# Page compressor by three half-width products with summed groups, and a state-space layer that steps two tokens at a time

**Profile.** The page is one execution under the profiler, slowest core; times in us unless marked ns, Lnnn a source line. Parts: engine busy times, 40 slices in busy tenths (PEclk is TensorE's granted clock), DMA queues, the critical chain, the costliest instruction groups (busy, mean ns, idle before and its releaser), DMA issues.

```text
span 1073.2 us, 20363 instructions
## 1 busy us (share of the span) xinstructions
PE 1016.0 (95%) x7952; PEld 839.3 (78%) x7952; DVE 628.9 (59%) x1211; ACT 209.1 (19%) x533; POOL 381.0 (36%) x425
## 2 busy tenths in 40 slices
PE   6899999999999999999999999999687999999995
PEld 5666666666777999999996777645576999999995
DVE  3737877643116987776444324588306697787454
ACT  3421000001323110111003132277303110111000
POOL 0614866663004665552000003342301565555000
PEclk9999999999999999999999999989898999999998
DMA  8916443431242566774445625557943344444441
GB/s 323 382 64 220 154 129 121 137 105 52 84 160 77 211 224 237 265 317 153 157 153 216 235 80 158 168 155 262 406 162 118 118 158 153 147 149 149 153 155 45
DMA packets 46989, 185.42 MB, mean 173 GB/s; under 512 B 6705, under 2 KB 28466, under 8 KB 32690
## 3 DMA queue, kind: packets, MB, share of 16 engines
q1 hardware_dynamic: 42098, 158.99, 41.9%
q0 software_dynamic: 4224, 18.88, 4.9%
q10 hardware_dynamic: 576, 6.29, 1.6%
HBM read 180.36 MB, written 10.02 MB: 177 GB/s over the span
## 4 chain that ended last, share of the span: by engine, by line
PE 84%; DVE 7%; DMA 3%; issue 2%; POOL 2%; ACT 1%; DVEq 0%; SPq 0%; POOLq 0%
PE banks L767 39%; PE banks L731 15%; PE banks L525 15%; PE banks L552 3%; DMA slabs<-in_slcv,value_rows 2%; PE banks L700 1%; DVE rstd L1749 1%; POOL projected L1627 1%; DMA slabs<-in_wfi 1%; PE banks L1143 1%; PE banks L1111 1%; PE banks L598 1%; PE banks L713 1%; PE banks L1100 1%; PE banks L936 1%
## 5 line engine op out<-in xcount | busy, mean ns | idle before, releaser
L731 PE MATMUL banks<-arena,phase 128*128 128x384 f32 x512 | 170.6, 490 | 0.0
L731 PEld LDWEIGHTS banks<-arena,phase 128*128 128x128 f32 x512 | 95.6, 190 | 63.3 <-issue 0.2
L1775 DVE TENSOR_TENSOR phase<-slabs 128x1024 f32<-128x1024 f32 x66 | 80.7, 1223 | 103.2 <-PE banks L767 54.2
L1643 POOL TENSOR_TENSOR projected<-projected,rstd 128x288 f32<-128x288 f32 x44 | 72.6, 1650 | 118.4 <-DVE projected L1823 118.4
L525 PE MATMUL banks<-normed,slabs 128*128 128x288 f32 (+1 forms) x416 | 109.4, 415 | 1.2 <-ACT normed L1300 1.2
L767 PE MATMUL banks<-normed,slabs 128*128 128x144 f32 x704 | 97.5, 290 | 6.4 <-ACT normed L1300 5.4
L767 PE MATMUL banks<-normed,phase 128*128 128x144 f32 x704 | 98.7, 288 | 0.1
L767 PE MATMUL banks<-projected,phase 128*128 128x144 f32 x704 | 95.8, 287 | 2.3 <-DVE phase L1778 1.5
L767 PEld LDWEIGHTS banks<-normed,slabs 128*128 128x128 f32 x704 | 91.7, 193 | 8.0 <-issue 8.0
L525 PEld LDWEIGHTS banks<-normed,slabs 128*128 128x128 f32 (+1 forms) x416 | 76.5, 190 | 26.8 <-ACT normed L1300 3.2
L767 PEld LDWEIGHTS banks<-projected,phase 128*128 128x128 f32 x704 | 90.1, 190 | 3.5 <-DVE phase L1778 1.9
(11 more groups left out here) (333 smaller groups left out, 1703.0 us busy)
## 6 DMA issues: line engine op xcount, KB each, us to landing
slabs<-in_wfi SPq DMA_DIRECT2D x44, 1024.0 KB, 4.7
slabs<-in_w SPq DMA_DIRECT2D x24, 1024.0 KB, 4.9
arena<-in_cmp SPq DMA_DIRECT2D x128, 192.0 KB, 2.8
slabs<-in_wfo SPq DMA_DIRECT2D x22, 1024.0 KB, 4.8
arena<-in_slck POOLq DMA_DIRECT2D x64, 96.0 KB, 3.3
arena<-in_slck SPq DMA_DIRECT2D x64, 96.0 KB, 3.5
out_win_old<-in_winold SPq DMA_DIRECT2D x8, 762.0 KB, 6.3
arena<-in_wink SPq DMA_DIRECT2D x4, 768.0 KB, 6.4
```

What stands on the lines that cost most here:

```text
L731: ins = nc.tensor.matmul(out.rearrange("p h (g s) -> p h g s", s=8), W1S[:, c, a, j, :], PG[b % 2][:, :, c * 8 + j, :, :].rearrange("p g h ...
L1643: ch.step(tt(up, up, RST[:, :], ALU.mult))
L1775: ch.step(tt(out[:, 0:1024].rearrange("p (s n) -> p s n", s=2), raw[:, 1024:1536].unsqueeze(1).to_broadcast([P, 2, 512]), raw[:, 0:1024].r ...
```

**Old kernel.**

- median of 3 runs: 1073.77 us (1071.6 to 1074.8)
- profiled execution: 1074.89 us, span 1073.2 us
- busy: PE, VectorE, GpSimd, ScalarE: 1016.0 (95%), 628.9 (59%), 381.0 (36%), 209.1 us (19%)
- chain that ended last: PE 84%, VectorE 7%, DMA 3%, GpSimd 2%
- the compressor's matmuls (L731): 15% of that chain, from 73.0 to 330.5 us

**Task.**

```python
def cmp_subblock_proj(kv, w1):                    # groups of 16 tokens, each times both halves of w1
    sub = kv.reshape(B, T // 16, 16, 3, 2, 64)
    w = w1.reshape(2, 16, 2, 64, 128)
    return jnp.einsum('bnjhce,ajcef->bnhacf', sub, w)

def cmp_tokens(proj, pe, w1, b1, w2):             # neighbours n and n+1 share a hidden row
    bias = jnp.einsum('jce,jcef->cf', pe, w1) + b1
    hid = proj[:, :-1, :, 0] + proj[:, 1:, :, 1] + bias
    return jnp.einsum('bnhcf,cfe->bnhce', jax.nn.gelu(hid), w2)

def s5_ssm(u, h0, ...):
    # h[t] = abar * h[t-1] + bbar @ u[t]  (complex),   y[t] = Re(c @ h[t]) + d * u[t]
    y = jax.nn.gelu(y)
    return y * jax.nn.sigmoid(y @ w_glu + b_glu), h[:, -1]
```

**Change tried.** From the third block on, the groups are split into even and odd. With weights A (a group as the later neighbour) and B (as the earlier one), P takes the even groups with one half of the weights, Q the odd ones with the other, and R takes the sums (even + odd groups) with the sum of both weights; the even hidden rows are R - P - Q, the odd ones Q + P shifted by one. Each is eight products of 192 columns. VectorE makes the group sums (`page_sums`) and, once, the weight sums, and combines the hidden rows; ScalarE copies P and Q out of PSUM and applies the activation afterwards. The first two blocks take four half-width products. The state-space layer becomes 6 units of 4 state tiles: the two tokens of a step enter one state update (inputs of the earlier one through a matrix already turned once), so a scan has 144 columns for 288 tokens, as two prompt segments of 64 steps and the samples; outputs of the later token come from the new state, those of the earlier one from the former state and a direct matrix. Two transposed matrix sets and the direct matrix are made first.

```diff
-S5_ORDER = [OCT * o + 4 * k + q for o in range(NO) for q in range(4) for k in range(2)]
-N_UNIT = NO * NSEG + NO
+S5_ORDER = list(range(SC))
+N_UNIT = 6
+TD = T // 2
+OUTPUTS_AT = {4: 0, 5: 1, 7: 2, 9: 3, 11: 4, 13: 5}
...
-PG = [AR[:, 6144 * s:6144 * s + 6144].rearrange("p (g c h s) -> p g c h s", g=NPG, c=16, h=H) for s in range(2)]
+PG = [AR[:, 6144 * s:6144 * s + 6144].rearrange("p (g c n) -> p g c n", g=NPG, c=4) for s in range(2)]
 BT = [HID[:, 4800 + 768 * r:5568 + 768 * r].rearrange("p (c n) -> p c n", n=P) for r in range(2)]
+BT2 = [XT[:, 768 * r:768 * r + 768].rearrange("p (c n) -> p c n", n=P) for r in range(2)]
+BX2 = [HID[:, 768 * r:768 * r + 768].rearrange("p (c j) -> p c j", j=32) for r in range(3)]
+CM2 = [W_[:, 4608 + 768 * r:5376 + 768 * r].rearrange("p (c j) -> p c j", j=32) for r in range(2)]
+K0 = M_[:, 0:192].rearrange("p (k j) -> p k j", j=32)
+HS = XT[:, 1536:1920].rearrange("p (r c b) -> p r c b", r=2, c=SC)
+XS = [HID[:, a:a + 1536].rearrange("p (g n) -> p g n", g=NPG) for a in (1536, 0)]
+WS0 = [Z_[:, a:a + 512].rearrange("p (j f) -> p j f", j=4) for a in (6 * T, 4224)]
+WS1 = [HID[:, a:a + 512].rearrange("p (j f) -> p j f", j=4) for a in (3072, 3584)]
+SPQ = HID[:, 4096:4480].rearrange("p (x h k) -> p x h k", x=2, h=H)
...
-S5W = [Hn_[:, 1024 * r:1024 * r + 1024] for r in range(2)]
-S5H = [XT[:, 1024 * r:1024 * r + 1024] for r in range(2)]
-S5G = M_[:, 512:1536]
+S5W = [Hn_[:, 1152 * r:1152 * r + 1152] for r in range(2)]
+S5H = [W_[:, 1152 * r:1152 * r + 1152] for r in range(2)]
+S5E = [W_[:, 2304 + 1152 * r:3456 + 1152 * r] for r in range(2)]
+S5G = M_[:, 512:1664]
...
+    def s5_turned_blocks():
+        pe.wait_ge(bx2_done, 2)
+        for r in range(2):
+            v = BX2[r].rearrange("p (k q) j -> p k (q j)", q=4)
+            for part in range(2):
+                key = ("bt2", r, part)
+                b = 2 * r + part
+                banks.fill(pe, key, b)
+                for k in range(4 * part, min(4 * part + 4, 6)):
+                    ins = nc.tensor.transpose(BK[b][:, P * (k % 4):P * (k % 4) + P], v[:, k, :], ident)
+                banks.filled(ins, key)
+    def s5_direct():
+        pe.wait_ge(cm_done, 1)
+        banks.fill(pe, "k0", 7)
+        for k in range(6):
+            for r in range(2):
+                for q in range(4):
+                    ins = nc.tensor.matmul(BK[7][32 * q:32 * q + 32, 32 * k:32 * k + 32], BX[r][:, 4 * k + q, :],
+                                           CM[r][:, 4 * k + q, :], start=(r == 0), stop=(r == 1))
+        banks.filled(ins, "k0")
...
+    def s5_in(m):
+        if m:
+            pe.wait_ge(bu_free, m)
+        for r in range(2):
+            for j, side in enumerate((BT2, BT)):
                 for q in range(4):
-                    at_ = (2 * r + k) * width
-                    ins = nc.tensor.matmul(BK[q][:, at_:at_ + width], BT[r][32 * q:32 * q + 32, 2 * o + k, :],
-                                           Z[32 * q:32 * q + 32, 2 * o + k, t0:t0 + width], start=True, stop=True)
+                    ins = nc.tensor.matmul(BK[q][:, TD * r:TD * r + TD], side[r][32 * q:32 * q + 32, m, :],
+                                           Z[32 * q:32 * q + 32, m, j:T:2], start=(j == 0), stop=(j == 1))
         ins.then_inc(bu_full, 1)
...
+    def s5_y(m):
+        pe.wait_ge(e_done, m + 1)
+        if m == 0:
+            banks.wait_given(pe, "k0")
+        if m:
+            pe.wait_ge(y_free, m)
+        former, states = (x[m % 2].rearrange("p (r q n) -> p r q n", r=2, q=4) for x in (S5E, S5H))
+        for q in range(4):
+            nc.tensor.matmul(BK[4][32 * q:32 * q + 32, 0:TD], K0[32 * q:32 * q + 32, m, :], Z[32 * q:32 * q + 32, m, 0:T:2],
+                             start=True, stop=False)
+        for r in range(2):
+            for q in range(4):
+                nc.tensor.matmul(BK[4][32 * q:32 * q + 32, 0:TD], CM2[r][:, 4 * m + q, :], former[:, r, q, :],
+                                 start=False, stop=(r == 1))
+        for r in range(2):
+            for q in range(4):
+                ins = nc.tensor.matmul(BK[4][32 * q:32 * q + 32, TD:T], CM[r][:, 4 * m + q, :], states[:, r, q, :],
+                                       start=(r == 0), stop=(r == 1))
         ins.then_inc(y_full, 1)
...
+    def rows_of(out, first):
+        return out[:, :, first:first + 64].rearrange("p h (g s) -> p h g s", s=4)
+    def compress_plain(blk, between=lambda i: None):
+        key = ("hc", 0, blk)
+        banks.fill(pe, key, 5 + blk)
+        if blk == 0:
+            pe.wait_ge(page_loaded[0], 16 * NPG)
+        even = BK[5 + blk][:, 0:192].rearrange("p (h n) -> p h n", n=64)
+        odd = BK[5 + blk][:, 192:387].rearrange("p (h n) -> p h n", n=65)
+        for i in range(16):
             a, j = i // 8, i % 8
             if i:
                 between(i)
...
+            nc.tensor.matmul(rows_of(even, 0), W1S[:, blk, a, j, :], by_pos(page_part(blk, a), j), start=(i == 0),
+                             stop=(i == 15), skip_group_check=True)
+            ins = nc.tensor.matmul(rows_of(odd, 1 - a), W1S[:, blk, a, j, :], by_pos(page_part(blk, 1 - a), j), start=False,
+                                   stop=(i == 15), skip_group_check=True)
+        banks.filled(ins, key)
+    def compress_product(blk, x):
+        c = blk % 2
+        b = (5 if blk < 2 * B - 1 else 6) + (x == "R")
+        key = ("hr" if x == "R" else "hx", blk)
+        if x != "Q":
+            banks.fill(pe, key, b)
+        if x == "P" and c == 0:
+            pe.wait_ge(page_loaded[(blk // 2) % 2], 16 * NPG * (blk // 4 + 1))
+        if x == "R" and blk < 4:
+            pe.wait_ge(ws_done, 2)
+        to = 192 if x == "Q" else 0
+        out = BK[b][:, to:to + 192].rearrange("p (h n) -> p h n", n=64)
+        for j in range(8):
+            if x == "R":
+                if j % 4 == 0:
+                    pe.wait_ge(xs_done, 2 * (blk - 2) + j // 4 + 1)
+                side, rows = (WS1 if c else WS0)[j // 4][:, j % 4, :], XS[c]
+            else:
+                side, rows = W1S[:, c, 1 if x == "P" else 0, j, :], page_part(blk, 0 if x == "P" else 1)
+            ins = nc.tensor.matmul(rows_of(out, 0), side, by_pos(rows, j), start=(j == 0 and x != "Q"), stop=(j == 7),
+                                   skip_group_check=True)
+        if x != "P":
             banks.filled(ins, key)
...
-    compress(0, 0, between=beside_first)
+    compress_plain(0, between=beside_first)
     for r in range(2):
         for part in range(2):
             banks.wait_given(pe, ("bt", r, part))
...
     for key in (("ms", 0, 4), ("ms", 0, 3), ("mto", 0), ("mo", 0, 2)):
         banks.wait_given(pe, key)
     pe.wait_ge(smat_loaded, 32)
+    def beside_second(i):
+        if i == 8:
+            s5_turned_blocks()
+            s5_direct()
+    compress_plain(1, between=beside_second)
+    compress_k(0)
+    for r in range(2):
+        for part in range(2):
+            banks.wait_given(pe, ("bt2", r, part))
     s5_in(0)
-    def beside_block(blk, i):
-        if i == 8 and blk == 1:
-            s5_in(1)
-    for blk in range(1, 2 * B):
+    for blk in range(2, 2 * B):
         b, c = blk // 2, blk % 2
-        compress(b, c, between=lambda i: beside_block(blk, i), products=range(8 if blk == 2 * B - 1 else 16))
-        if c == 0 and b:
+        compress_product(blk, "P")
+        if blk < 2 * B - 1:
+            compress_product(blk, "Q")
+        if c == 0:
             compress_v(b - 1)
-        if c == 1:
+        else:
             compress_k(b)
-        for n in outputs_beside(blk - 1):
-            s5_y(n)
-        if blk + 1 < N_UNIT:
-            s5_in(blk + 1)
+        if blk in OUTPUTS_AT:
+            s5_y(OUTPUTS_AT[blk])
+        if c == 0 and blk // 2 < N_UNIT:
+            s5_in(blk // 2)
+        if blk < 2 * B - 1:
+            compress_product(blk, "R")
...
-    compress(B - 1, 1, products=range(8, 16))
+    compress_product(2 * B - 1, "Q")
+    compress_product(2 * B - 1, "R")
...
+        if norm == 2:
+            last_hidden(0)
...
+    def hidden_rows(c):
+        return HCMP[c].rearrange("p (h n) -> p h n", h=H)
+    def hidden_plain(blk):
+        key = ("hc", 0, blk)
         banks.take(act, key)
-        src = BK[5 + c][:, 0:387].rearrange("p (h n) -> p h n", n=129)[:, :, 1:1 + NCMP]
-        if b:
-            banks.take(act, ("ck" if c == 0 else "cv", b - 1))
-        banks.give(A(HCMP[c].rearrange("p (h n) -> p h n", h=H), src, ACT.Gelu_apprx_tanh, bias=CB[:, c:c + 1]), key)
+        even = BK[5 + blk][:, 0:192].rearrange("p (h n) -> p h n", n=64)
+        odd = BK[5 + blk][:, 192:387].rearrange("p (h n) -> p h n", n=65)
+        A(hidden_rows(blk)[:, :, 0:NCMP:2], even, ACT.Gelu_apprx_tanh, bias=CB[:, blk:blk + 1])
+        banks.give(A(hidden_rows(blk)[:, :, 1:NCMP:2], odd[:, :, 1:64], ACT.Gelu_apprx_tanh, bias=CB[:, blk:blk + 1]), key)
+    def copy_products(blk):
+        key = ("hx", blk)
+        banks.take(act, key)
+        if blk > 2:
```

(244 more changed lines are left out.)

149 lines of the change are left out of this document (27 added, 122 removed).

**Outcome.** Change in run time: -3.4%.

The median fell from 1074.28 to 1038.49 us (1037.13 to 1039.24), ratio 0.9663 with a 95% interval of 0.9645 to 0.9682. The profiled execution has a span of 1036.3 us.

A forecast was written before the change was run, and what follows sets the result against it. The prediction took TensorE to bound the stage between 95 and 204 us. TensorE loses about 34 us and waits with the longer start add 5 us: 1073.8 - 34 + 5 = 1045 us, range 1034 to 1063.

The forecast's parts named there:

- TensorE bounds the stage: Between 95 and 204 us TensorE is busy nearly every microsecond at full clock; work leaving it shortens the end unless VectorE takes its place.
- Compressor: Compressor matmuls on TensorE: a block falls from 10.7 to 8.5 us; 14 blocks save 29 us, the first two cost 1.5 more.
- State-space layer: State-space matmuls on TensorE: inputs save about 9 us, outputs keep their time, turned and direct matrices add some 3 us.
- Waits and the longer start: Next inputs delayed by the first unit after the page sums, and a longer chain of small steps at the start: 5 us added.
- VectorE just keeps up: For a pair of compressor blocks, VectorE needs an estimated 18 us beside TensorE's 20 us, so it should just keep up.
- The way to slower: VectorE, disturbed by GpSimd, needs some 27 us per pair over five pairs, TensorE waits: about 1080 us; chance of slower 0.05.

**Why the prediction was right, and which term was mis-sized.**

The forecast was 1045 us (1034 to 1063), reached by taking 34 us from TensorE and adding 5 us of waits. In the table "three products" is the compressor with P, Q and R, "two-token steps" the state-space layer in 6 units, and "group sums" VectorE's sums of even and odd groups. Each ratio is to runs of the kernel before in the same rounds (their medians were 1073.13 to 1074.28 us).

| kernel | us | ratio to before (95%) | gated product starts at |
|---|---|---|---|
| before | 1074.28 | | 275.46 |
| three products and two-token steps (the change) | 1038.49 | 0.9663 (0.9645 to 0.9682) | 240.85 |
| two-token steps alone | 1074.19 | 1.0013 (0.9999 to 1.0027) | 271.15 |
| three products alone | 1095.97 | 1.0227 (1.0202 to 1.0251) | 294.86 |
| three products alone, third one earlier | 1080.29 | 1.0062 (1.0045 to 1.008) | 279.78 |
| three products alone, no group sums | 1054.26 | 0.9818 (0.9786 to 0.985) | 253.19 |
| the change, no group sums | 1035.51 | 0.9661 (0.9631 to 0.9691) | 238.06 |
| the change, group sums twice | 1059.9 | 0.9895 (0.9869 to 0.9921) | 261.29 |

**The main cause.** Three half-width products take 8.00 us of TensorE per block in place of 10.42 us, 34 us over 14 blocks, and that is nearly all that the change gains. It is gained only because the two-token state-space layer makes the room for it on VectorE. With the state-space layer of before, group sums and 15 scan units keep VectorE busy 25.79 of 26 us in the better of two orders, and the kernel is 0.6 or 2.3% slower than before; with the group sums left out there it takes 1054.26 us, 1.8% less than before. With the 6 longer units VectorE needs 17 to 18 us of a pair's 20.1 us, and TensorE sets the pace. Neither half pays alone over the whole kernel: +0.13% (interval across zero) and +0.6% or more; together -3.4%. Up to the start of the gated product the two-token steps alone gain 4.3 us, the three products alone lose 4.3 us in the better order, and both together gain 34.6 us. For the half with the three products this holds for the two orders of work that were tried.

**TensorE bounds the stage (right).** It is busy 19.0 of 19 us in the steady stretches of the changed kernel, and it was full before.

**Compressor, predicted 29 - 1.5 = 27.5 us, measured about 34 us (mis-sized).** The forecast had 14 blocks save 29 us and the first two, with four half-width products, cost 1.5 us more. The price of a 192-column matmul was put at 178 ns, on a line through 333 ns for 384 columns and 139 ns for 144. Both were busy time divided by count, and the 139 ns was far off: that group takes turns with others, and each turn counts its last matmul's tail, which overlaps the next group. By starts, six 144-column matmuls of the kernel before follow in 0.73 us, 122 ns each:

```profile
332.10 0.65 PE L767 MATMUL banks<-normed,slabs 128*128 128x144 f32 x4
332.59 0.41 PE L767 MATMUL banks<-normed,phase 128*128 128x144 f32 x2
332.83 0.65 PE L767 MATMUL banks<-normed,slabs 128*128 128x144 f32 x4
```

So there is hardly a fixed part: 122/144 = 0.85 ns a column, 10.42 us/32/384 = 0.85, and 5.29 us/32/192 = 0.86 in the changed kernel. A quarter of the columns less was a quarter of the time less, and the first two blocks cost nothing more: a pair of their 192-column matmuls follows the last in 0.33 us, so 64 take 10.4 us. The 6.5 us by which 1045 us was too high is about the size of this error; what the other terms missed nearly cancels. The Trainium skill, "TensorE: Matmul & The Clock Gate", in "Back-to-back issue gap" gives for an isolated matmul at full clock a gap that grows with the columns and has a fixed part of 2.5 ns; these float32 rows agree in that they show next to no fixed part. For a stream of weight loads and matmuls the same section of the Trainium skill has 81 ns at 128 columns and 131 ns at 512; these rows do not follow that, with 122 ns at 144 columns and 326 ns at 384.

**State-space layer, predicted 9 - 3 = 6 us, measured about 5 us (right).** The forecast had the inputs save 9 us (288 fewer matmuls at its 35 ns are 10), the outputs keep their time, and the new matrices cost 3 us. Before, a unit of prompt tokens took 0.58 + 1.05 us of TensorE and one of samples 0.39 + 1.02 us, 12 x 1.63 + 3 x 1.41 = 23.8 us. Now six take 1.50 + 1.23 us, and the transposes and the direct matrix 2.4 us once: 18.8 us. The inputs saved 8.3 us, the outputs cost 0.9 us more. The two-token steps alone brought the gated product 4.3 us forward, and the whole kernel nothing: late in layer 1 TensorE stood idle 2.8 us longer in waits for which the profile names nothing, and then worked 3 us at a granted clock of 0.50, its 1.2 GHz level, which neither the kernel before nor the changed one did there.

**Waits and the longer start, predicted 5 us, measured about 5 us (right).** Between 102 and 146 us TensorE waits 1.6 us for the first unit's banks and 1.8 us for a hidden row behind VectorE; 0.6 and 0.4 us more stand at the end. After the 1.8 us the granted clock is 0.5, its 1.2 GHz level, and the first outputs of the state-space layer take 2.7 us in place of 1.5 us. That is 5.6 us; a wait of 0.7 us in the kernel before is gone, so 4.9 us. The first matmul of the compressor starts 0.5 us later. These are stretches of the changed kernel (from and to, length, busy us and instructions of TensorE, its weight loads, VectorE, ScalarE and GpSimd, then the clock, the DMA share and GB/s):

```profile
130.00:131.00 1.00, 0.91 (x9) 0.72 (x12) 1.00 (x2) 0.97 (x5) 1.00 (x2) 0.60 0.86 298
131.00:132.00 1.00, 1.00 (x20) 0.48 (x20) 1.00 (x1) 0.89 (x4) 1.00 (x2) 0.50 0.80 178
...
134.00:135.00 1.00, 1.00 (x29) 0.84 (x22) 1.00 (x2) 0.00 (x0) 1.00 (x2) 1.00 0.47 154
```

The sum 33.9 + 5.0 - 4.9 = 34 us leaves 1 us of the stage's 35.1 us unassigned (from the first compressor matmul to the gated product, 202.4 us before and 167.3 us after). Behind the gated product the changed kernel is another 2.3 us shorter; the kernels in the table take between 795.4 and 801.3 us there, and what sets that was not looked into.

**VectorE just keeps up, 18 us against 20 us a pair (right).** It is busy 15.8 to 16.9 of 19 us, so 17 to 18 us of a pair. How near the limit that is, the doubled sums show: VectorE is then busy 23.76 of 24 us, about one pair, and the kernel loses 21 us. The forecast named GpSimd as the danger, with scans nearly doubled in their mean; the mean was 1.96 us where a scan beside an idle GpSimd took 1.22 us, and single ones took up to 2.28 us.

**The way to slower, VectorE at 27 us a pair and 1080 us (did not occur in the change).** It is what the three products with the old state-space layer do: VectorE busy 25.79 of 26 us, 27.5 us a pair and 1080.29 us in the better order. The 1080 us were meant for the changed kernel, so that the time agrees so closely is luck.

**What to carry to other kernels.**

Before trading TensorE columns for element work on another engine, add up that engine's time in the same stretch: here the trade lost by itself and won 3.4% together with a second change, worth 4.3 us in the stage and nothing over the whole kernel alone, that cut the element work. Judge such changes together, and not each by its own run. Take the price of a matmul from the distance of starts in a timeline, since busy time over count is too high (139 against 122 ns) where groups take turns.

**What the runs showed of the hardware.**

Group sums on VectorE, both inputs in SBUF, depend on what GpSimd does meanwhile. Four of them took 3.56 us while GpSimd was idle and 5.92 us while it was busy throughout (timeline of VectorE, then the two stretches; GpSimd is the fifth engine):

```profile
101.81 3.56 DVE L2128 TENSOR_TENSOR hidden<-arena 128x768 f32<-128x768 f32 x4 [11.37 <-DMA arena<-in_cmp]
...
128.82 5.92 DVE L2128 TENSOR_TENSOR hidden<-arena 128x768 f32<-128x768 f32 x4
```

```profile
101.80:105.30 3.50, 3.50 (x35) 3.34 (x28) 3.49 (x5) 0.00 (x0) 0.00 (x0) 1.00 0.52 153
128.80:134.70 5.90, 4.91 (x78) 3.55 (x78) 5.90 (x6) 2.92 (x8) 5.90 (x5) 0.71 0.58 173
```

The Trainium skill, "SBUF — State Buffer", in "Who interferes with whom" says that a VectorE instruction with two SBUF inputs contends with a GpSimd instruction that reads SBUF; the trace agrees, with a mean of 1.48 against 0.89 us a sum. The mean hides two sizes (shortest, median and longest of all 28 sums in ns, then two operations of GpSimd, beside a sum and beside none):

```profile
L2128 DVE TENSOR_TENSOR hidden<-arena x28: 949/1048/2035, 101.8 to 230.6; 128x768 f32<-128x768 f32 x28
```

```profile
131.94 1.01 POOL L1830 TENSOR_TENSOR slabs<-normed,phase 128x64 f32<-128x64 f32 x1
...
118.71 0.30 POOL L1830 TENSOR_TENSOR slabs<-normed,phase 128x64 f32<-128x64 f32 x1
```

One sum (its overlap with the next included) took 0.95 us alone, about 1.05 us beside these 64-element operations of GpSimd and about 2.03 us beside its 512-element ones; the small operations of GpSimd grew from 0.30 to 1.01 us. That is as if the two engines took turns, one instruction each, so that the price of a sum would hang on the length of the other engine's instruction; no run tests this.

A wait of TensorE can cost more than its length. Behind each of the four longest waits of the three products alone (6.5 to 6.9 us), 32 small matmuls took 1.98 or 1.99 us in place of 1.12 us; the granted clock behind one of them, from 173.7 to 175.8 us, was 0.50. A wait of 1.6 us in the changed kernel, at 108 us, was followed by no lower clock, one of 1.8 us at 128 us was; in the three products alone one of 1.95 us, at 234 us, was not. So the length of the single wait did not settle it.
